# Token transposes tile by tile at three places, a router with its columns as weights, and a first gather that yields transposed tokens

## What was changed

`pe_modulated_tiles` transposes all eight chunks of one tile before it goes to the next one, at three places: ahead of the first block's last up-projection, of the second block's input projection, and of the router; at the second of these in the tile order 0, 2, 1, 3. `pe_router` makes the router's 16 columns (32 with what follows them) the weights and the 512 tokens the moving side; feature chunk kc goes into partition group kc % 4 of one bank. ScalarE copies the bank out, and four matmuls with the 128x16 matrix `router_pick`, which has a one in each group for each expert, add the groups and transpose them into logits. `pe_first_gather` takes `y` as weights and the one-hot columns as the moving side, so that expert 0's tokens come out transposed; the copy and the second transposing of `pe_gathered` fall away for that expert. The rows of the gate go behind the choice, and their copies behind ScalarE's exponential and VectorE's gather.

```diff
--- before.py
+++ after.py
@@ -92,7 +92,7 @@
     "hyena_products": "yr yi middle_back",
     "split": "fall fall_step fall_out fall_sums fallen fall_fourth fall_last split split_out split_sum split_fourth split_last weight_sums token_sums",
     "norms": "mean half_square mean_square inv_rms normed normed_half group_means group_inv_rms",
-    "router": "logits logits_less_max exp_logits affinity",
+    "router": "router_pick router_sums router_psum logits_psum logits logits_less_max exp_logits affinity",
     "mlstm": "decay_log decay unmasked weighted inter state_part first_direction head_square gained_gate o_gate log_weights",
 }.items() for what in kinds.split()}
 
@@ -190,7 +190,7 @@
         self.slab_ring.append(self.region[:, REGION - DC * SLAB_N:])
         self.slab_ring.append(self.hT[:, :, :].rearrange("p c n -> p (c n)"))
         self.slab_ring.append(self.region[:, REGION - 2 * DC * SLAB_N:REGION - DC * SLAB_N])
-        self.slab_ring.append(self.tile("router", [P, DC * N_EXP]))
+        self.slab_ring.append(self.tile("router", [P, (DC + 1) * N_EXP]))
         self.vecs = self.tile("vecs", [P, DC, 32])
         self.pick = self.tile("pick", [P, 4])
         self.mods = self.tile("mods", [P, 2, 48, 2])
@@ -577,6 +577,18 @@
             pe.wait_ge(*k.ev("normed_half", key, t, c // 4))
             mm = pe.transpose(bank[:, t * P:(t + 1) * P], src[:, t, c * P:(c + 1) * P], k.ident[:, :])
         mm.then_inc(*pe.done("transposed", key, c))
+
+
+def pe_modulated_tiles(pe, k, key, src, order):
+
+    for t in order:
+        for c in range(DC):
+            if t == order[0]:
+                pe_bank(pe, k, ("T", key, c))
+            pe.wait_ge(*k.ev("normed_half", key, t, c // 4))
+            mm = pe.transpose(k.bank(("T", key, c))[:, t * P:(t + 1) * P], src[:, t, c * P:(c + 1) * P], k.ident[:, :])
+            if t == order[-1]:
+                mm.then_inc(*pe.done("transposed", key, c))
 
 
 def act_modulated(act, k, key, tiles, a, b, dst, waits):
@@ -2560,6 +2572,7 @@
 
 def dve_second_out(dve, k):
     stage = "second_out"
+    dve_router_pick(dve, k)
     for r in range(2):
         n = slice(r * 512, (r + 1) * 512)
         dve.wait_ge(*k.ev("row", "second_g1", r))
@@ -2572,6 +2585,18 @@
             dve.tensor_tensor(k.x[:, t, n], k.x[:, t, n], k.y[:, t, n], ALU.add).then_inc(*dve.done("added", stage, t, r))
             if r == 1:
                 dve_normed_halves(dve, k, "ffn", k.x, k.y, t, added_to(stage))
+
+
+def dve_router_pick(dve, k):
+
+    pick = k.cols("router_pick", N_EXP)
+    dve.wait_ge(*k.ev("ident"))
+    dve.memset(k.slab_ring[-1][:, DC * N_EXP:], 0.0).then_inc(*dve.step())
+    dve.tensor_tensor(pick, k.ident[:, 0:N_EXP], k.ident[:, 32:32 + N_EXP], ALU.add).then_inc(*dve.step())
+    for g in (64, 96):
+        dve.wait_ge(*dve.stepped())
+        dve.tensor_tensor(pick, pick, k.ident[:, g:g + N_EXP], ALU.add).then_inc(
+            *(dve.step() if g == 64 else dve.done("router_pick")))
 
 
 def act_second_out(act, k):
@@ -2625,7 +2650,7 @@
 
     k.ev.same(("slab_read", "region_end"), "yi", 1, 1)
     k.ev.same(("slab_read", "region"), "gemm", ("second_out", 1, TT_X - 1))
-    k.ev.same(("slab_read", "hT"), "gemm", ("router", 0, TT_X - 1))
+    k.ev.same(("slab_read", "hT"), "router_psum")
     end, tokens, middle = range(N_SLABS, N_SLABS + 3)
     k.holder.update({end: "region_end", middle: "region", tokens: "hT"})
     first, second, third, fourth = k.slab_turn
@@ -2657,6 +2682,39 @@
             between()
             k.held_banks = set()
     k.ev.same(("past", *key), "slab_read", slabs[-1])
+
+
+def pe_router(pe, k, ex):
+
+
+    bank = pe_bank(pe, k, "router_sums")
+    pe.wait_ge(*k.ev("slab", ("router", 0, 0)))
+    pe.wait_ge(*k.ev("router_pick"))
+    weights = k.flat_slab(("router", 0, 0))
+    for kc in range(DC):
+        pe.wait_ge(*k.ev("modulated", "ffn", kc))
+        g = 32 * (kc % 4)
+        mm = pe.matmul(bank[g:g + 32, :], weights[:, kc * N_EXP:kc * N_EXP + 32], k.hT[:, kc, :], kc < 4, kc >= 4)
+    mm.then_inc(*pe.done("router_psum"))
+    bank = pe_bank(pe, k, "logits")
+    pe.wait_ge(*k.ev("router_sums"))
+    for t in range(TT_X):
+        mm = pe.matmul(bank[:, t * N_EXP:(t + 1) * N_EXP], ex.scrap[:, t * P:(t + 1) * P], k.cols("router_pick", N_EXP),
+                       True, True)
+    mm.then_inc(*pe.done("logits_psum"))
+
+
+def pe_first_gather(pe, k, ex):
+
+    pe.wait_ge(*k.ev("chosen", 0))
+    for half in range(2):
+        bank = pe_bank(pe, k, ("gather", 0, half))
+        for c in range(4):
+            at = half * 512 + c * P
+            for t in range(TT_X):
+                mm = pe.matmul(bank[:, c * CAP:(c + 1) * CAP], k.y[:, t, at:at + P], ex.hot[:, t, 0:CAP], t == 0, t == TT_X - 1)
+        mm.then_inc(*pe.done("gathered_psum", 0, half))
+    k.ev.same(("rows_psum", 0, 1), "gathered_psum", 0, 1)
 
 
 def pe_choose(pe, k, ex, e):
@@ -2852,10 +2910,10 @@
 
 
 def pe_experts(pe, k, ex):
-    pe_token_gemm(pe, k, "router", D, [(0, N_EXP)], k.hT, TT_X, modulated_chunk(k, "ffn"))
+    pe_router(pe, k, ex)
     pe_choose(pe, k, ex, 0)
-    pe_gather(pe, k, ex, 0)
-    pe_gathered(pe, k, ex, 0)
+    pe_rows(pe, k, "second_g2", k.mod2[:, 40:48, 0])
+    pe_first_gather(pe, k, ex)
     pe_turn(pe, k, ex, 0)
     for e in range(N_EXP):
         for n in chosen_in(e):
@@ -2890,9 +2948,12 @@
 
 
 def act_experts(act, k, ex):
+    act.wait_ge(*k.ev("router_psum"))
+    act.activation(ex.scrap, k.bank("router_sums"), ACT.Copy).then_inc(*act.done("router_sums"))
+    k.ev.same(("freed", "router_sums"), "router_sums")
     act.wait_ge(*k.ev("logits_less_max"))
     act.activation(ex.ex, ex.ex, ACT.Exp).then_inc(*act.done("exp_logits"))
-    act_gather(act, k, ex, 0)
+    gate_halves(act, k, ex, 0)
     act_turn(act, k, ex, 0)
     for e in range(N_EXP):
         for s in range(N_S):
@@ -2919,12 +2980,12 @@
 
 
 def dve_experts(dve, k, ex):
-    for t in range(TT_X):
-        dve.wait_ge(*k.ev("gemm", ("router", 0, t)))
-        dve.tensor_copy(ex.ex[:, t, :], k.bank(("router", 0, t))[:, 0:N_EXP]).then_inc(*dve.done("logits", t))
-        k.ev.same(("freed", ("router", 0, t)), "logits", t)
+    dve.wait_ge(*k.ev("logits_psum"))
+    dve.tensor_copy(ex.ex, k.bank("logits")[:, 0:TT_X * N_EXP].rearrange("p (t e) -> p t e", e=N_EXP)).then_inc(
+        *dve.done("logits"))
+    k.ev.same(("freed", "logits"), "logits")
     mx = k.cols("router_softmax", 8)
-    dve.wait_ge(*k.ev("logits", TT_X - 1))
+    dve.wait_ge(*k.ev("logits"))
     dve.tensor_reduce(mx[:, 0:4], ex.ex, ALU.max).then_inc(*dve.step())
     dve.wait_ge(*dve.stepped())
     dve.tensor_tensor(ex.ex, ex.ex, mx[:, 0:4].unsqueeze(2).to_broadcast([P, TT_X, N_EXP]), ALU.subtract).then_inc(
@@ -2940,6 +3001,7 @@
     dve.wait_ge(*k.ev("affinity"))
     dve_choose(dve, k, ex, 0)
     dve_gather(dve, k, ex, 0)
+    gate_halves(dve, k, ex, 1)
     for e in range(N_EXP):
         if e:
             dve_expert_out(dve, k, ex, e - 1, 1)
@@ -3334,13 +3396,13 @@
     pe_attention(pe, k, hd[1], "L1x", pairs)
     pe_rows(pe, k, ("L1x", "g1"), k.cols(("L1x", "g1"), 8))
     pe_out(pe, k, "L1x", TT_X, len(pairs), DC)
-    pe_modulated(pe, k, ("L1x", 2), k.y, TT_X)
+    pe_modulated_tiles(pe, k, ("L1x", 2), k.y, range(TT_X))
     pe_rows(pe, k, ("L1x", "g2"), k.cols(("L1x", "g2"), 8))
     pe_split_up(pe, k, "L1x")
     pe_split_down(pe, k, "L1x")
 
     sb = Second(k)
-    pe_modulated(pe, k, "mix", k.y, TT_X)
+    pe_modulated_tiles(pe, k, "mix", k.y, (0, 2, 1, 3))
     pe_feature_gemm(pe, k, "qk", 1024, k.hT, T_X, modulated_chunk(k, "mix"))
     pe_token_gemm(pe, k, "vo", D, VO_RANGES, k.hT, TT_X, none)
     pe_hx(pe, k, sb)
@@ -3349,8 +3411,7 @@
     pe_to_features(pe, k, "second", k.y, TT_X, lambda t: [k.ev("hyena", t)], range(4, DC))
     pe_token_gemm(pe, k, "second_out", D, OUT_RANGES, k.hT, TT_X, lambda t, kc: [k.ev("features", "second", kc)],
                   tokens=second_features(k, sb))
-    pe_modulated(pe, k, "ffn", k.y, TT_X)
-    pe_rows(pe, k, "second_g2", k.mod2[:, 40:48, 0])
+    pe_modulated_tiles(pe, k, "ffn", k.y, range(TT_X))
     pe_experts(pe, k, Experts(k))
 
 
@@ -3425,7 +3486,6 @@
     copy_hyena_features(act, k, 1)
     act_second_out(act, k)
     act_modulated(act, k, "ffn", TT_X, k.cols("ffn", 8), k.mod2[:, 24:32, 0], k.hT, [k.ev("columns", "ffn")])
-    gate_halves(act, k, Experts(k), 0)
     act_experts(act, k, Experts(k))
 
 
@@ -3562,7 +3622,6 @@
     dve_second_out(dve, k)
     dve_scale_cols(dve, k, "ffn", k.mod2, 2, 0, 32, k.g_ffn)
     dve_modulated(dve, k, "ffn", TT_X, k.cols("ffn", 8), k.mod2[:, 24:32, 0], k.hT, [k.ev("columns", "ffn")])
-    gate_halves(dve, k, Experts(k), 1)
     dve_experts(dve, k, Experts(k))
```

## The program it belongs to

```python
h = rms_norm_2(x, g_mix[l]) * (1 + sc1) + sh1          # "mix"; the first block's "L1x, 2" has the same form
p = h @ w_in[l] + b_in[l]
...
hf = rms_norm_2(x, g_ffn[l]) * (1 + sc2) + sh2         # "ffn"
x = x + gt2 * expert_choice_moe(hf, w_router[l], w_gate[l], w_up[l], w_down[l])

def expert_choice_moe(xn, w_router, w_gate, w_up, w_down):
    B, T, D = xn.shape                                 # 1, 512, 1024
    cap = EC_CAPACITY_FACTOR * T // N_EXPERTS          # 64 tokens for each of 16 experts
    aff = jax.nn.softmax((xn @ w_router).astype(jnp.float32), axis=-1)
    g, idx = lax.top_k(jnp.swapaxes(aff, 1, 2), cap)
    bidx = jnp.arange(B)[:, None, None]
    xs = xn[bidx, idx]
    hid = jax.nn.silu(jnp.einsum('becd,edf->becf', xs, w_gate)) * jnp.einsum('becd,edf->becf', xs, w_up)
    y = jnp.einsum('becf,efd->becd', hid, w_down) * g[..., None].astype(xn.dtype)
    return jnp.zeros_like(xn).at[bidx, idx].add(y)
```

## Where the time went without the edit

| what | value |
|---|---|
| median of 3 runs | 3470.53 us (3469.86 to 3471.03) |
| the profiled execution's own time | 3469.79 us |
| its span, mean granted clock | 3467.7 us, 0.973 |
| TensorE matmul busy | 3219.6 us, 93% |
| VectorE busy | 1578.1 us, 46% |
| ScalarE busy | 679.5 us, 20% |
| DMA | 696.43 MB, mean 201 GB/s |
| chain that ended last | PE 76%, DMA 10%, DVE 9%, issue 2%, ACT 2% |

### Profiler output for the unedited kernel

One profiled execution on the slowest core, in us unless ns is written; L12 is line 12 of the kernel. 1 busy time (PEld: TensorE's weight loads), 2 busy tenths in 40 slices (PEclk: granted clock), 3 DMA queues, 4 the chain that ended last, 5 costly groups with the idle time before them and its releaser, 6 DMA issues.

```text
span 3467.7 us, 40866 instructions
## 1 busy us (share of the span) xinstructions
PE 3219.6 (93%) x16636; PEld 2008.8 (58%) x16636; DVE 1578.1 (46%) x3622; ACT 679.5 (20%) x1618; POOL 218.5 (6%) x261
## 2 busy tenths in 40 slices
PE   7997979999999999699999989997899999999997
PEld 3544656847874454566874445453456656566655
DVE  2325774767765653774345631587332222121211
ACT  2203641102210011552220020351110000000001
POOL 1100000001100110000110010032000000000000
PEclk9999999999999999899999999999899999999999
DMA  8421003644544343111223421102289999999997
GB/s 341 169 117 73 1 1 115 259 174 159 241 170 194 147 173 121 37 38 73 75 95 148 191 88 73 43 1 101 103 359 427 427 427 427 427 427 427 426 428 309
DMA packets 51979, 696.43 MB, mean 201 GB/s; under 512 B 6319, under 2 KB 6858, under 8 KB 9872
## 3 DMA queue, kind: packets, MB, share of 16 engines
q1 hardware_dynamic: 49264, 686.69, 48.4%
q0 software_dynamic: 2528, 7.13, 0.7%
HBM read 691.70 MB, written 2.10 MB: 200 GB/s over the span
## 4 chain that ended last, share of the span: by engine, by line
PE 76%; DMA 10%; DVE 9%; issue 2%; ACT 2%; POOL 1%; SPq 0%; DVEq 0%; POOLq 0%; ACTq 0%
PE psum L132 72%; PE psum L135 4%; DMA slab<-in_w_up 4%; DVE stats L154 2%; DMA slab<-in_w_gate 1%; ACT region L138 1%; DVE region L141 1%; DMA region<-in_w_up 1%; DMA hT<-in_w_up 1%; DMA region<-in_w_down 1%; DMA slab<-in_w_mod 1%; DMA slab<-in_w_down 1%; DMA hT<-in_w_gate 1%; DVE region L151 1%; DVE psum L141 1%
## 5 line engine op out<-in xcount | busy, mean ns | idle before, releaser
L132 PE MATMUL psum<-region 128*64 128x256 f32 (+9 forms) x3012 | 595.7, 425 | 67.4 <-ACT region L138 50.8
L132 PE MATMUL psum<-slab,region 128*64 128x256 f32 (+1 forms) x3104 | 604.5, 430 | 33.7 <-DMA slab<-in_w_down 14.7
L132 PE MATMUL psum<-slab,hT 128*128 128x512 f32 (+2 forms) x1408 | 556.8, 552 | 0.8 <-DVE hT L148 0.8
L132 PEld LDWEIGHTS psum<-region 128*64 128x64 f32 (+3 forms) x3012 | 336.7, 171 | 276.7 <-issue 155.9
L132 PEld LDWEIGHTS psum<-slab,region 128*64 128x64 f32 (+1 forms) x3104 | 306.6, 149 | 291.9 <-issue 184.2
L138 ACT ACTIVATE region<-psum 128x256 f32<-128x256 f32 (+2 forms) x410 | 152.4, 394 | 1617.5 <-PE psum L132 1297.3
L132 PE MATMUL psum<-hT,slab 128*128 128x256 f32 (+1 forms) x1444 | 421.2, 448 | 7.3 <-DVE hT L141 6.9
L132 PEld LDWEIGHTS psum<-slab,hT 128*128 128x128 f32 x1408 | 262.0, 193 | 267.6 <-issue 262.8
L132 PEld LDWEIGHTS psum<-hT,slab 128*128 128x128 f32 x1444 | 273.5, 192 | 132.2 <-issue 94.8
L141 DVE TENSOR_TENSOR region<-region 128x128 f32<-128x128 f32 (+6 forms) x443 | 137.7, 322 | 194.1 <-PE psum L132 172.9
L135 PE MATMUL psum<-ident,region 128*128 128x128 f32 x1176 | 185.4, 290 | 26.0 <-DVE region L151 10.0
(11 more groups left out here) (258 smaller groups left out, 3158.5 us busy)
## 6 DMA issues: line engine op xcount, KB each, us to landing
slab<-in_w_mlp_out SPq DMA_DIRECT2D x40, 2048.0 KB, 8.1
slab<-in_w_gate SPq DMA_DIRECT2D x38, 2048.0 KB, 29.4
slab<-in_w_down SPq DMA_DIRECT2D x37, 2048.0 KB, 28.3
slab<-in_w_up SPq DMA_DIRECT2D x35, 2048.0 KB, 26.7
slab<-in_w_mod SPq DMA_DIRECT2D x24, 2048.0 KB, 10.3
slab<-in_w_mlp_in SPq DMA_DIRECT2D x24, 2048.0 KB, 8.7
slab<-in_w_in SPq DMA_DIRECT2D x21, 2048.0 KB, 7.9
region<-in_w_up SPq DMA_DIRECT2D x20, 2048.0 KB, 24.2
```

The lines of the kernel that those rows point to most:

```text
L132: return self.real.matmul(out, lhsT, rhs, start=start, stop=stop) if self.real else Dry()
```

## A guess before measuring

The prediction took the expert stage, the program's last quarter, to be bound by the weight stream. It summed 7.8 us before the experts and 2.2 and 2.7 us at two earlier stages to 12.7, giving 3457.8 us, range 3451.5 to 3463.5.

## Measured

New time over old: 0.9988, so close to no change.

The changed kernel takes 3466.06 us (median of 20 runs, 3462.47 to 3468.25), the kernel before 3470.6 us (20 runs, 3468.02 to 3471.91): ratio 0.9988, 95% interval 0.9982 to 0.9993. That is 4.5 us less; 12.7 were forecast, and the time lies above the stated range. The profiled executions are 3467.63 us after (span 3465.5) and 3469.79 us before (span 3467.7), so the two traces differ by 2.2 us. The after one lies in the upper part of its runs: of the twenty, those with a mean granted clock of 0.971 have spans of 3464.4 to 3466.1 us, those with 0.973 of 3460.4 to 3463.9.

The account below looks back on a forecast made before the run.

Parts of the forecast that it names:

- the expert stage hangs on its first slab: Sixteen experts, last quarter: the weight stream binds, so starting the first expert earlier should move the end by as much.
- The router and the transposes ahead of it: Before the experts: tile-by-tile transposes, a router of eight 512-column matmuls and moved gate rows bring logits about 7.5 us earlier.
- The gather: Expert 0's 32 matmuls of 64 columns take 9.3 us, 0.7 more than before; dropped copy and second transposing save 1.0 us.
- The two earlier places: Two earlier stages: 21 of 29 transposes move into idle time, 4 us each; after modulation, 2.2 and 2.7 us gained.
- The strongest way to no gain: Lower TensorE clock: gather and first expert slab lose about 5 and 4 us, earlier stages give nothing; about 3471 us; same 0.09.

## Looking back

### Why the time fell by 4.5 us and not by 12.7

The main cause of the outcome is TensorE's clock. The new router and the transposes ahead of it bring the logits 8.7 us earlier, counted from the last normalised tile. The new gather, whose matmuls move only 64 columns, then runs at half clock from end to end: 13.91 us, where the old form took 8.57. With the old gather put back into the changed kernel the time was 3462.22 us, 8.1 us below the kernel before instead of 4.5; with the new gather alone, on the kernel before, it was 3476.34 us, 5.1 us slower. Between the changed kernel and the one with the old gather the medians lie 3.8 us apart, so the new gather lost about 4 to 5 us where a gain of 0.3 had been counted. The other part is the two earlier places: 4.9 us were counted, and the transposes moved there alone gave 0.2 us, which is no difference. Against these two losses stand 1.2 us that the router and its transposes brought beyond what had been counted.

Point by point:

- **That the expert stage hangs on its first slab** was right. From the issue of the first load that waits for a slab to the end of the span it was 941.2 us before and after, and 941.1 to 941.6 us in all the experiments; the DMA share was 1.01 from 2700 to 3400 us in every one.
- **The router and the transposes ahead of it, 7.5 us**, were right in their mechanism and a little low: 8.7 us. The terms named for them (1.5 us for the transposes, 9.25 less about 3 for the router, about 1 for the gate rows) add up to 8.75, not 7.5, and that this meets the measured sum is in part luck: with the router and the gate rows alone 6.3 us came where 7.25 had been counted, which leaves 2.4 for the transposes where 1.5 had been. In that run the router's eight matmuls of 512 columns, in four groups of partitions, took 1.98 us. The Trainium skill, page "TensorE: Matmul & The Clock Gate", section "Part 3: Packing small matmuls", says that matmuls whose outputs lie in different groups of 32 partitions run at the same time. The trace agrees: their 16 records one after another would take 6.9 us at the 0.43 us that a record of this width takes at full clock in the old gather.
- **The gather, "by the router's 0.29 us each they take 9.3 us"**, is the first step that failed. The 0.29 was a mean over two clocks: the router's matmuls had begun at 1.00 and ended at 0.50. The new gather had no part at 1.00, and its 32 matmuls took 0.43 us each. At full clock they take 0.22: with wide matmuls put ahead of it, it ran 18 records in 2 us (two belong to a matmul), until the clock fell again. The 1.0 us of copy and second transposing that the form does save was lost as well, since the twelve transposing records behind the gather took 2.77 us for 1.53, and the first expert's slab 4.77 us for 3.67.
- **The two earlier places, "I count 2.2 and 2.7 us"**, are the second step that failed. The saving was priced only up to the start of the products. There much of it came (they start 1.2 and 3.0 us earlier), but TensorE's clock took it back behind that point. At the first place the products had half clock for most of their run: the first 16 records took 5.32 us for 3.62, and the place ended 0.3 us later than before. At the second about 2.2 us were still there when the first results were copied out. Then 1.6 us went 100 us further on, in the same input projection: 64 records that move 16 columns lost the clock earlier than before (9.88 us of weight loads for 8.57), and the wide ones behind them were slower too (9.32 us for 8.99). In all four traces with the transposes moved and the second place otherwise as in the changed kernel the loads of the thin records span 9.83 to 9.88 us, in the three without 8.48 to 8.57. With the idle time of the second place filled by repeated transposes its products ran at full clock and their first results came 1.9 us earlier, but the thin records then took 11.21 us and 0.3 us was left behind them.
- **The strongest way to no gain** was the right mechanism, a lower clock behind thinner work, with 5 us for the gather and nothing from the earlier places, and both of these came; the 4 us that it put on the first expert's slab came to 1.1 us. It was set aside as unlikely; the kernel's own router, losing the clock while it ran, had been in the profile.

The sum of the two traces, counted to the load: 0.1 us later at the last tile, 8.7 less to the logits, 0.1 more to the gather, 6.4 more from the start of the gather to the load (21.2 us for 14.8), 2.2 us less in all. The medians say 4.5. The runs of the changed kernel spread over 5.8 us, and the shorter ones have a higher mean clock (0.973 for 0.971), which suggests that in some of them less was lost; in which place, one trace cannot show. The same code can keep the clock in one run and lose it in another: 28 records of 129 columns later in the block, which no run changed, took 3.52 us at 1.00 in the run with the idle time filled and 5.21 us in the one with the moved transposes alone.

The Trainium skill, page "TensorE: Matmul & The Clock Gate", section "Part 1: The HAM clock gate", says that a gate passes half or all of the clock pulses by how busy the engine has been of late. The traces agree with the two levels, 0.50 and 1.00 wherever a window does not span a step. They differ on "busy" if that is read as the profile's busy share: the thin gather was busy 4.00 of every 4.00 us and stayed at 0.50. There the measurement decides.

What stays open: a gather kept at full clock to its end was not tried, nor was the first of the two earlier places with its idle time filled. Why the clock falls earlier in the 16-column records when they start earlier, and why it held in the 129-column ones of one run, no run here shows.

### What to carry to other kernels

Before a matmul is made cheaper by fewer moving columns, or moved into idle time, read the granted clock of the stretch around it and price the work behind it at both levels: here the same 64 matmul records cost 13.9 us at one and would cost 7.1 at the rate seen at the other, and the old form with more column work ended sooner. Then follow what was gained past the next stretch of thin matmuls, and not only to the next product: 2.2 us gained at one place were 0.6 us after 64 thin records. A mean taken over a stretch in which the clock changes is no price for another stretch. Where a stream of weights sets the end, one instruction, the first load that waits for a buffer, tells from the trace what a change ahead of it is worth.

### What the runs showed of the hardware

TensorE's granted clock can stay at 0.50 through 13.9 us of matmuls back to back, if each moves 64 columns (0.43 us a matmul), and can fall from 1.00 in the midst of matmuls that move 16 columns without a gap between them (0.71 in a window of 4 us, fully busy); it did so in the router before and, in every trace, in the 64 records of the input projection. Eight matmuls of 512 columns that started in the same place, behind the same idle time and at the same 0.50, brought it back to 1.00 within their 9.5 us. The clock stayed at 1.00 while transposes of 128 columns filled 3.73 of 4.00 us. In four groups of 32 partitions of one PSUM bank, 16 records of 512 columns took 1.98 us, where one such record takes 0.43 us.
